# Seven half-size products for gate and up in three feed-forward blocks

**Profiler page.** One profiled execution on the slowest core, in us unless ns is written; L12 is line 12 of the kernel. 1 busy time (PEld: TensorE's weight loads), 2 busy tenths in 40 slices (PEclk: granted clock), 3 DMA queues, 4 the chain that ended last, 5 costly groups with the idle time before them and its releaser, 6 DMA issues. The chain is left out here.

```text
span 2823.2 us, 38779 instructions
## 1 busy us (share of the span) xinstructions
PE 2733.2 (97%) x16250; PEld 2191.5 (78%) x16250; DVE 1312.7 (46%) x1851; ACT 847.7 (30%) x1269; POOL 562.7 (20%) x387
## 2 busy tenths in 40 slices
PE   7999898999999999999999999999999999999998
PEld 5868755778888788888868888888888756888886
DVE  3454668453332643435455433454334566543433
ACT  3232135521212421213263221232222346421212
POOL 2000123422112230213201212122021100031202
PEclk8999989989999999999999999999999999999999
DMA  8250310123232233323203323233232240333221
GB/s 279 62 165 24 102 38 5 60 75 105 90 105 79 86 105 96 99 87 108 79 13 108 102 92 100 79 105 104 90 104 79 64 105 1 96 98 105 90 93 42
DMA packets 256942, 248.24 MB, mean 88 GB/s; under 512 B 25972, under 2 KB 252088, under 8 KB 256640
## 3 DMA queue, kind: packets, MB, share of 16 engines
q1 hardware_dynamic: 256562, 245.70, 27.8%
q10 hardware_dynamic: 206, 0.06, 0.0%
HBM read 241.52 MB, written 2.12 MB: 86 GB/s over the span
## 5 line engine op out<-in xcount | busy, mean ns | idle before, releaser
L537 DVE TENSOR_TENSOR dense_wt_lo<-ring,dense_wt_hi 128x2048 fp32r<-128x2048 f32 (+1 forms) x177 | 436.8, 2468 | 290.2 <-ACT dense_wt_hi L522 290.2
L522 ACT CAST dense_wt_hi<-ring 128x2048 fp32r<-128x2048 f32 (+1 forms) x177 | 328.1, 1854 | 758.9 <-PE bank L764 752.8
L1276 POOL TENSOR_TENSOR dense_act_hi<-dense_act,const 128x512 fp32r<-128x512 f32 x110 | 212.8, 1935 | 1307.2 <-DVE dense_act L1268 1307.2
L764 PE MATMUL bank<-feat_hi,dense_wt_hi 128*128 128x512 f32 x1344 | 414.6, 390 | 0.0
L764 PE MATMUL bank<-feat_hi,dense_wt_lo 128*128 128x512 f32 x1344 | 413.7, 389 | 0.0
L764 PE MATMUL bank<-feat_lo,dense_wt_hi 128*128 128x512 f32 x1344 | 413.7, 389 | 0.0
L764 PEld LDWEIGHTS bank<-feat_hi,dense_wt_hi 128*128 128x128 f32 x1344 | 252.3, 188 | 53.3 <-issue 1.0
L764 PEld LDWEIGHTS bank<-feat_lo,dense_wt_hi 128*128 128x128 f32 x1344 | 252.3, 188 | 52.4
L764 PEld LDWEIGHTS bank<-feat_hi,dense_wt_lo 128*128 128x128 f32 x1344 | 252.3, 188 | 52.4
L764 PE MATMUL bank<-dense_act_hi,dense_wt_hi 128*128 128x512 f32 x912 | 281.5, 390 | 1.0 <-POOL dense_act_lo L1278 0.9
L764 PE MATMUL bank<-dense_act_hi,dense_wt_lo 128*128 128x512 f32 x912 | 280.8, 389 | 0.0
(11 more groups left out here) (631 smaller groups left out, 3842.2 us busy)
## 6 DMA issues: line engine op xcount, KB each, us to landing
ring<-in_ffn_w_gate SPq DMA_DIRECT2D x44, 1024.0 KB, 5.4
ring<-in_ffn_w_up SPq DMA_DIRECT2D x44, 1024.0 KB, 5.4
ring<-in_ffn_w_down SPq DMA_DIRECT2D x32, 1024.0 KB, 5.0
ring<-in_ada_w SPq DMA_DIRECT2D x24, 1024.0 KB, 7.5
ring<-in_ffn_w_down SPq DMA_DIRECT2D x16, 768.0 KB, 4.2
ring<-in_w_ffn_gate SPq DMA_DIRECT2D x11, 1024.0 KB, 5.4
ring<-in_w_ffn_up SPq DMA_DIRECT2D x11, 1024.0 KB, 5.4
ring<-in_w_in SPq DMA_DIRECT2D x8, 1024.0 KB, 5.8
```

Of the source, the lines that this page charges most:

```text
L522: self.nc.scalar.copy(self.wh[:, n % 2, 0:words], K.ring[:, n % RING, 0:words]).then_inc(K.high_done, 1)
L537: self.nc.vector.tensor_tensor(self.wl[:, n % 2, 0:words], K.ring[:, n % RING, 0:words], self.wh[:, n % 2, 0:words].bitcast(F32), ALU.subt ...
L764: lasts[m] = pe.matmul(outs[m], a, b, start=n == 0 and p == 0, stop=end and p == 2)
L1276: nc.gpsimd.tensor_tensor(ah[:, f, :], a[:, i % 2, :], K.k("ones")[:, 0:1].broadcast_to([P, T]), ALU.mult)
```

**Starting point.**

| what | value |
|---|---|
| median of three runs | 2825.6 us |
| span of the profiled execution | 2823.2 us |
| TensorE busy | 2733.2 us (97%), 16250 matmuls |
| VectorE busy | 1312.7 us (46%) |
| ScalarE busy | 847.7 us (30%) |
| GpSimd busy | 562.7 us (20%) |
| mean granted TensorE clock | 0.984 |
| DMA | 248.24 MB, mean 88 GB/s |

**Reference program.**

```python
D_MODEL, SEQ, D_FF_2 = 1024, 512, 2816

def swiglu(x, w_gate, w_up, w_down):
    return (jax.nn.silu(x @ w_gate) * (x @ w_up)) @ w_down

def second_block(x, ...):
    h = x
    for layer in range(2):
        h = h + 0.5 * swiglu(rms_norm_2(h, norm_ffn[layer, 0]), gate, up, down)   # layer 1: changed
        hn = rms_norm_2(h, norm_mix[layer])
        h = h + (pool_fox_mixer(hn, ...) if layer == 0 else mla_mixer(hn, ...))    # output products: changed
        h = h + 0.5 * swiglu(rms_norm_2(h, norm_ffn[layer, 1]), gate, up, down)   # both layers: changed
    return rms_norm_2(h, norm_final)
```

**Modification.** In the blocks ffn3, ffn4 and ffn5, the up and gate columns of one tile of 128 hidden features form a matrix of 1024 by 256, cut into four blocks of 512 by 128 (rows in halves; up and gate). The activations are cut into four blocks of 512 features by 256 tokens. The block product is made with seven products (P1 to P7) instead of eight, in Winograd's form, each of 4 x 3 matmuls of 256 tokens. Sums of weight blocks (four per tile) are made by GpSimd in the ring's slot, sums of activation blocks once per block before it starts. The results are partial sums in PSUM; VectorE copies one of them to SBUF before each of the two additions of PSUM partials (after P2 and after P7). Weights are split per block of 512 elements into six buffers, with a lead of five. The hidden high part moves from GpSimd to ScalarE. Groups are now 4, 6, 6 and 6 tiles, and down products come in 4 (first group) or 6 rows. The two mixer output products and the MLA input product use the same six buffers. The diff's core:

```diff
+BLOCKS = 6
+LEAD = BLOCKS - 1
+BW = 4 * P
+HT = T // 2
+GROUPS = (4, 6, 6, 6)
+STARTS = (0, 4, 10, 16)
+OPERAND = {"P1": "b11", "P2": "b21", "P3": "b22", "P4": "t4", "P5": "t1", "P6": "t2", "P7": "t3"}
+def ffn_order():
+    order = []
+    def unit(*steps):
+        order.extend(("unit", u, product) for u, product in steps)
+    def down(g, e, j):
+        order.append(("down", g, e, j))
+    unit((0, "P1"), (0, "P5"), (1, "P1"), (1, "P5"), (0, "P2"), (1, "P2"), (0, "P6"), (1, "P6"), (0, "P7"), (1, "P7"),
+         (0, "P4"), (0, "P3"), (1, "P4"), (2, "P1"), (1, "P3"), (2, "P2"), (2, "P5"))
+    for u in range(2, KF - 1):
+        unit((u, "P6"), (u + 1, "P1"), (u, "P7"), (u + 1, "P2"), (u + 1, "P5"), (u, "P4"), (u, "P3"))
...
+class Blocks:
+    def __init__(self, K, st):
+        self.K, self.nc = K, K.nc
+        self.wh, self.wl = st.sb("wt_hi", [P, BLOCKS, BW], F32R), st.sb("wt_lo", [P, BLOCKS, BW], F32R)
+        self.sums = st.sb("wt_sum", [P, BW])
+        self.s_high, self.s_low, self.s_used = st.sems("block_high", "block_low", "block_used")
+        self.s_s13, self.s_s2, self.s_s4 = st.sems("weight_sum_1_3", "weight_sum_2", "weight_sum_4")
+        self.items, self.units = [], []
...
+                self.items.append({"P1": (n, part(0), None), "P2": (n, part(1), None), "P4": (n, part(3), None),
+                                   "P5": (n, self.sums[:, :], (self.s_s13, 2 * v + 1)), "P7": (n, part(2), (self.s_s13, 2 * v + 2)),
+                                   "P6": (n, part(0), (self.s_s2, v + 1)), "P3": (n, part(1), (self.s_s4, v + 1))}[p])
...
+    def high(self, act, i):
+        if i < len(self.items):
+            n, src, need = self.items[i]
+            if need:
+                act.wait_ge(*need)
+            else:
+                self.K.wait_loaded(act, n)
+            if i >= BLOCKS:
+                act.wait_ge(self.s_used, i - BLOCKS + 1)
+            self.nc.scalar.copy(self.wh[:, i % BLOCKS, :], src).then_inc(self.s_high, 1)
+    def low(self, dve, i):
+        if i < len(self.items):
+            dve.wait_ge(self.s_high, i + 1)
+            self.nc.vector.tensor_tensor(self.wl[:, i % BLOCKS, :], self.items[i][1], self.wh[:, i % BLOCKS, :].bitcast(F32),
+                                         ALU.subtract).then_inc(self.s_low, 1)
+    def sums_before(self, pool, u):
+        if u < len(self.units):
+            n, t = self.units[u][0], self.nc.gpsimd.tensor_tensor
+            a11, _, a21, a22 = (self.K.raw(n)[:, a * BW:(a + 1) * BW] for a in range(4))
+            self.K.wait_loaded(pool, n)
+            if u:
+                pool.wait_ge(self.s_low, self.units[u - 1][1][2] + 1)
+                pool.drain()
+            t(self.sums[:, :], a21, a22, ALU.add).then_inc(self.s_s13, 1)
+            pool.drain()
+            t(a21, a11, a21, ALU.subtract).then_inc(self.s_s13, 1)
+    def sum_first(self, pool, u):
+        if u < len(self.units):
+            n, (i1, _, _) = self.units[u]
+            a11 = self.K.raw(n)[:, 0:BW]
+            pool.wait_ge(self.s_low, i1 + 1)
+            pool.drain()
+            self.nc.gpsimd.tensor_tensor(a11, self.sums[:, :], a11, ALU.subtract).then_inc(self.s_s2, 1)
+    def sum_last(self, pool, u):
+        if u < len(self.units):
+            n, (_, i2, _) = self.units[u]
+            s2, a12 = (self.K.raw(n)[:, a * BW:(a + 1) * BW] for a in range(2))
+            pool.wait_ge(self.s_low, i2 + 1)
+            pool.drain()
+            self.nc.gpsimd.tensor_tensor(a12, a12, s2, ALU.subtract).then_inc(self.s_s4, 1)
+    def product(self, pe, i, out, feats, start, rows=range(4), stop=True, shared=False):
+        h, l = self.wh[:, i % BLOCKS, :], self.wl[:, i % BLOCKS, :]
+        for k in rows:
+            xh, xl = feats(k)
+            w = slice(k * P, (k + 1) * P)
+            pe.matmul(out, h[:, w], xh, start=start and k == 0, stop=False, skip_group_check=shared)
+            pe.matmul(out, h[:, w], xl, start=False, stop=False, skip_group_check=shared)
+            last = pe.matmul(out, l[:, w], xh, start=False, stop=stop and k == 3, skip_group_check=shared)
+        return last
...
+    def operand(self, name, k):
+        K = self.K
+        if name in ("t2", "t3", "t4"):
+            o = ("t2", "t3", "t4").index(name)
+            return tuple(x[:, o, k, :] for x in self.extra)
+        row, half = {"b11": (k, 0), "t1": (k, 1), "b21": (4 + k, 0), "b22": (4 + k, 1)}[name]
+        return tuple(x[:, row, half * HT:(half + 1) * HT] for x in (K.fh, K.fl))
...
+    def pool(self, pool, q):
+        t = self.nc.gpsimd.tensor_tensor
+        f, f4 = self.f[q % 2], self.f4[q % 2]
+        if q:
+            pool.wait_ge(self.s_lo, 6 * (q - 1) + 4)
+        pool.wait_ge(self.s_f, 2 * q + 1)
+        t(self.t1, f[:, HT:T], f[:, 0:HT], ALU.subtract).then_inc(self.s_t, 1)
+        pool.drain()
+        pool.wait_ge(self.s_f, 2 * q + 2)
+        t(self.t2, f4[:, HT:T], self.t1, ALU.subtract).then_inc(self.s_t, 1)
+        t(f[:, HT:T], f4[:, HT:T], f[:, HT:T], ALU.subtract).then_inc(self.s_t, 1)
+        pool.drain()
+        pool.wait_ge(self.s_lo, 6 * q + 1)
+        t(f[:, 0:HT], f4[:, 0:HT], self.t2, ALU.subtract).then_inc(self.s_t, 1)
...
+def ffn_blocks(K, sec, name, ahead, operands=False, exact=False):
...
+    a = lambda u: K.bank[2 * (u % 2)][:, lo]
+    b = lambda u: K.bank[2 * (u % 2)][:, hi]
+    c = lambda u: K.bank[2 * (u % 2) + 1][:, lo]
...
+        def unit(n, u, p, rows=range(4)):
+            o = OPERAND[p]
+            if u < 2:
+                pe.wait_ge(now.s_lo, now.ready(o, rows[-1]))
+            if 0 in rows:
+                pe.wait_ge(B.s_low, base + n + 1)
+                if p == "P1" and u >= 2:
+                    pe.wait_ge(s_e4, u - 1)
+                elif p == "P5" and u >= 2:
+                    pe.wait_ge(s_e5, u - 1)
+                elif p == "P6":
+                    pe.wait_ge(s_e1, u + 1)
+                elif p == "P7":
+                    pe.wait_ge(s_u2, u + 1)
+                elif p in ("P4", "P3"):
+                    pe.wait_ge(s_e3, u + 1)
+            out = {"P2": b, "P5": c, "P3": c}.get(p, a)(u)
+            last = B.product(pe, base + n, out, lambda k: sec.operand(o, k), p in ("P1", "P5"), rows, shared=True)
+            if 3 in rows:
+                last.then_inc(B.s_used, 1)
...
+            if n in split:
+                u = split[n]
+                f = u - STARTS[group(u)]
+                act.wait_ge(s_act, u + 1)
+                nc.scalar.copy(sec.act_hi[:, f, :], sec.gate[:, u % 2, :]).then_inc(s_ah, 1)
+            if step[0] == "unit" and step[2] == "P6":
+                u = step[1]
+                act.wait_ge(B.s_used, base + n + 1)
+                if u >= 2:
+                    act.wait_ge(s_e5, u - 1)
+                nc.scalar.copy(sec.u2[:, u % 2, :], a(u)).then_inc(s_u2, 1)
+            if step[0] == "unit" and step[2] == "P3":
+                u = step[1]
+                act.wait_ge(s_gate, u + 1)
+                nc.scalar.activation(sec.gate[:, u % 2, :], sec.gate[:, u % 2, :], ACT.Silu).then_inc(s_silu, 1)
...
+            if n in scaled:
+                u = scaled[n]
+                g = sec.gate[:, u % 2, :]
+                dve.wait_ge(s_silu, u + 1)
+                v.tensor_tensor(g, g, K.rs[:, :], ALU.mult)
+                dve.drain()
+                v.tensor_tensor(g, g, sec.up[:, u % 2, :], ALU.mult).then_inc(s_act, 1)
...
+            if step[0] == "unit":
+                u, p = step[1], step[2]
+                up, gate = sec.up[:, u % 2, :], sec.gate[:, u % 2, :]
+                if p in ("P2", "P7", "P4", "P3"):
+                    dve.wait_ge(B.s_used, base + n + 1)
+                if p == "P2":
+                    v.tensor_copy(up[:, lo], b(u))
+                    dve.drain()
+                    v.tensor_tensor(up[:, lo], a(u), up[:, lo], ALU.add).then_inc(s_e1, 1)
+                elif p == "P7":
+                    if u >= 2:
+                        dve.wait_ge(s_al, u - 1)
+                    v.tensor_copy(gate[:, hi], c(u))
+                    dve.drain()
+                    v.tensor_tensor(gate[:, hi], a(u), gate[:, hi], ALU.add).then_inc(s_e3, 1)
+                elif p == "P4":
+                    if u == 0:
+                        dve.wait_ge(now.s_rs, 1)
+                    v.tensor_tensor(gate[:, lo], a(u), K.rs[:, lo], ALU.mult).then_inc(s_e4, 1)
+                    dve.drain()
+                    v.tensor_tensor(gate[:, hi], gate[:, hi], K.rs[:, hi], ALU.mult).then_inc(s_gate, 1)
+                elif p == "P3":
+                    dve.wait_ge(s_u2, u + 1)
+                    v.tensor_tensor(up[:, hi], c(u), sec.u2[:, u % 2, :], ALU.add).then_inc(s_e5, 1)
+            elif step[3] == GROUPS[step[1]] // 2 - 1:
+                e = step[2]
+                dve.wait_ge(B.s_used, base + n + 1)
+                for m, k in enumerate(tiles(e)):
```

(181 more changed lines are left out.)

473 lines of the change are left out of this document (383 added, 90 removed).

**Outcome.** Run time went up by 3.7%.

The changed kernel takes 2925.91 us (median, 2924.35 to 2935.09); the kernel before, run beside it, 2822.72 us. The ratio is 1.0373, 95% interval 1.0347 to 1.0398: slower by 103 us.

The account below looks back on a forecast made before the run. TensorE bound the old kernel, VectorE moving close: 10.08 us TensorE per tile; VectorE's 9.1 plus up to 4.3 us for GpSimd, less overlap and slack, gave about 11.1 us, 20 us over 66 tiles: 2845 us, range 2775 to 2910.

Parts of the forecast that it names:

- the mechanism that was named: In the changed blocks, VectorE and GpSimd do not run freely side by side: a 2.29 us subtraction took 3.15 us.
- TensorE's own work: Gate and up products: 84 matmuls every 0.12 us, 10.08 us per tile against 10.81, gaining 48 us over 66 tiles.
- VectorE's own work: Per tile, seven subtractions, two full-width multiplies and seven half-width operations come to 9.1 us, before drains.
- the slack of the down products: Down products leave VectorE and GpSimd some slack, so a tile averages about 11.1 us, 0.3 us over before.
- That discount: Per tile, PSUM work, waits and down-product slack absorb part of GpSimd's 4.3 us, leaving about 11.1 us on average.
- The price of 0.86 us: Each of five GpSimd operations per tile takes 0.86 us from VectorE, 4.3 us before what PSUM work and waits hide.
- VectorE's copies: Two new copies per tile, counted among VectorE's seven half-width operations at 0.42 us for 256 elements.

**Why the prediction was wrong in its size.**

The kernel was forecast to become slower, by about 20 us to 2845 us with 2910 us as the upper end; it became 103 us slower, 2925.9 us. The direction held and so did the mechanism that was named; one term of the sum was sized too small and others were missing.

**TensorE's own work: right.** Seven half-size products were costed as 84 matmuls every 0.12 us, 10.08 us per tile of 128 hidden features against 10.81 before. With GpSimd's weight sums cut to 32 of 512 columns, TensorE was busy for all 50.00 of 50 us and took 10.08 us per tile. Of the eighth that the arithmetic saves, 7% is left, but it is there: TensorE's busy time in the kernel fell by 45.8 us in that run, where 48 had been forecast.

**VectorE's own work: right.** It was costed at 9.1 us per tile without GpSimd beside it. In the same run it was busy for 44.10 of 50 us, some 8.96 us per tile (its gate multiplies followed each other every 10.16 us).

**The cause of the loss: named, and sized too small.** The main cause is that GpSimd's weight sums and VectorE's operations on two SBUF operands take turns. With those sums cut to 32 columns, and every instruction and wait left in place, the kernel took 2806.96 us, 119 us less than the changed kernel and 0.5% less than the kernel before (ratio 0.9948, interval 0.9928 to 0.9968). That run also makes the sums ready earlier. But four spare GpSimd additions per tile, for which nothing waits and which delay no sum, cost 54 us (2979.86 us), so sharing alone costs time. The Trainium skill, "SBUF — State Buffer", section "Who interferes with whom", says that a VectorE instruction with two SBUF inputs contends with a GpSimd instruction that reads SBUF, and calls the shared port pair an exclusive lock. The traces agree: VectorE's subtraction ends 0.54 to 0.56 us behind the GpSimd operation beside it, and its reads of PSUM stay at 0.41 us.

**The step that failed.** The prediction charged up to 0.86 us of VectorE's time per GpSimd operation, 4.3 us per tile, which with the 9.1 us makes 13.4. It then let waits, PSUM work and the slack of the down products take off 2.3 us, to land on an average of 11.1 us per tile. That discount failed. Well inside a group the tile took 12.66 us: VectorE was busy for 11.43 us of it (45.14 of 50 us), 2.5 us more than with the sums cut, and the distance between its gate multiplies grew by the same 2.5 us, from 10.16 us. In one such tile of ffn3 four subtractions and a gate multiply were stretched by 3.1 us: the subtractions took 1.37, 0.93 and 2.65 us (the last two together), 0.69 us each when alone, and the multiply 1.30 instead of 0.43. This holds TensorE up: VectorE's additions release TensorE's next product, and its gate multiply holds up the SiLU, behind which ScalarE's copy for the next product waits. The slack of the down products was real but small: the first tile behind them took 10.07 us and the next 12.58, as if the lead of five blocks of weights had then been used up. Averaged over a group of six, the tile took 11.9 us and not 11.1: 1.1 us over before, where 0.3 had been forecast.

The price of 0.86 us had come from one subtraction, 3.15 us long instead of 2.29, that began at 1901.27 us of the trace of the kernel before, while this operation was running:

```profile
1900.99 1.28 POOL L1278 TENSOR_TENSOR dense_act_lo<-dense_act,dense_act_hi 128x512 fp32r<-128x512 f32 x1
```

It is thus what was left of that operation, and not a fixed price. In the changed kernel an operation of VectorE lost 0.24 to 1.1 us.

**The terms that were missing.** The sum had nothing for the starts of the three blocks. Their first four tiles took 83 to 84 us each where four tiles of the old block average 65.6; 4.3 us of each start are work of the fifth tile done early, so the loss is about 40 of the 101 us in the spans. TensorE sits idle for 13 of the 83 us. Its mean granted clock there is 0.92, where it was 1.00 before; it falls below 1.00 around the stretches where TensorE sat idle (0.80 in 10 us of ffn4's start in which TensorE was busy for 2.61). Over half of the idle time is one wait of 7.4 us in each start, for VectorE's addition behind P2 of the third tile, and the cause is the same: in the second block, five operations of VectorE before it took 8.23 us beside GpSimd's weight sums, and some 3.4 when alone. Cutting the weight sums brought this wait to 2.3 us and the starts to 75 to 77 us; cutting the activation sums in front of them to 32 of 256 columns saved 8 us in the whole kernel. Of the 10 us that remain per start with narrow weight sums, 4.3 are the fifth tile's work. TensorE is idle there for 5 to 7 us, 2.6 to 3.0 of them for such additions and 2.1 to 4.1 for the low parts of the activation blocks.

Nothing was counted either for the attention stage with its input and output products, 12 us longer, and for the last group of the first block, 13 us longer than those of the other two. In that group TensorE waits 6.4 us at once for the low part of an activation block of the next feed-forward block. Cutting the weight sums took 5 us off the attention stage; what the rest is made of stays open.

**VectorE's copies: little or no part of the loss.** The sum counted the two copies out of PSUM as VectorE time (0.41 us each). With ScalarE making them the kernel took 2920.25 us, 5.7 us less with overlapping intervals, and the tile still 12.67 us: the two subtractions behind them then took 3.14 instead of 2.65 us and still ended 0.55 us behind GpSimd's operation.

**GpSimd's time as a flat price: wrong too.** Two spare GpSimd additions per tile of 256 columns cost 8.7 us in all, four cost 54 us. The first pair stretched mainly one subtraction (1.10 us instead of 0.69), and 0.27 us of that went into an idle moment of VectorE; the second pair also met its two full-width multiplies, 1.10 and 0.94 us instead of 0.69.

**What to carry to other kernels.**

Before moving elementwise work on SBUF to GpSimd, look at what VectorE does on two SBUF operands at that time and, for the worst case, add the two durations as if on one engine. Here that gives 13.0 us per tile, an estimate from the rows (7 x 0.685, 2 x 0.69 and 0.43 us for VectorE, 5 x 1.28 us for GpSimd), where 12.66 were measured; what falls into idle moments costs less, as two spare additions did. VectorE's work on PSUM can be left out of that sum, and here taking 0.82 us of it per tile off VectorE gained nothing while VectorE waited for a turn. Saving 7% of TensorE's time with more elementwise work pays only if that work doesn't stand between two products. And where a stage starts anew, cost the start by itself, with the clock that TensorE has there.

**What had not been expected of the hardware.**

- The alternation is so regular that a change of one side's work moves nothing: 12.66 us per tile with VectorE's copies, 12.67 us without.
- A GpSimd addition in the turn-taking grows as well, from 1.28 to 1.54 us; VectorE's subtraction beside it ends 0.40 us after GpSimd's next operation has begun (1625.03 against 1624.63 us).
- VectorE's busy share doesn't show the loss: 45.14 of 50 us in the changed kernel, 44.10 with the weight sums cut, though it did a quarter more tiles in the latter (12.66 / 10.16 = 1.25); the time waited for a turn counts as busy.
